# Expert stage of a hybrid decoder step: V products summed over four blocks, and a second group of 16 tokens by gathered rows

## The chip, the cores and the metric

The kernel runs on one core of a Trainium2 chip. The metric is device time of one execution in microseconds (us), lower is better. TensorE (PE, with its weight loads as PEld), VectorE (DVE), ScalarE (ACT), GpSimd (POOL) and the queue engine SyncE (SP) run side by side and wait for one another by semaphores.

## The reference, cut to what matters

One layer of a hybrid decoder (a recurrent branch and a differential attention, merged) ends in a mixer of single-neuron experts, for 512 prompt tokens and 8 sample tokens, 520 in all. Only this mixer changes:

```python
def peer_ffn(xn, lp):
    ...
    q = (x @ lp['peer_wq']).reshape(N, PEER_HEADS, 2, PEER_DHALF)
    s = jnp.einsum('nhcd,ckd->nhck', q, lp['peer_subkeys']).astype(F32)
    v1, i1 = lax.top_k(s[:, :, 0], PEER_TOPK)
    v2, i2 = lax.top_k(s[:, :, 1], PEER_TOPK)
    cand = (v1[..., :, None] + v2[..., None, :]).reshape(N, PEER_HEADS, PEER_TOPK * PEER_TOPK)
    sc, ci = lax.top_k(cand, PEER_TOPK)
    ...
    idx = e1 * N_KEYS + e2
    gate = jax.nn.softmax(sc, axis=-1)
    ...
        hid = jnp.einsum('td,thkd->thk', xb, u_tab[ib]).astype(F32)
        hid = jax.nn.gelu(hid, approximate=False) * gb
        return jnp.einsum('thk,thkd->td', hid.astype(xb.dtype), v_tab[ib])
```

Each token has 8 heads of 16 experts out of 128 x 128. An expert is a row of 1024 numbers in the table U and one in V: the token's product with U's row, through gelu and a gate, weighs V's row.

## The kernel before, in words

The kernel has two ways to an expert. For most tokens (DT = 376) it goes through the whole tables: block by block of 128 experts, hidden values of all 376 tokens, gelu, times a dense matrix of gates that is zero almost everywhere, times V. For the other 144 it gathers the rows that are chosen: 128 tokens ("sparse"), one token to a partition, 8 x 16 = 128 rows each for U and for V; and one group of 16 tokens ("wide"), with 8 heads x 16 tokens on the 128 partitions, 16 rows each. So 144 gathers of [128, 1024] for U, and after them 144 for V.

Four stages bear on the change. `peer_choose` makes queries and scores, takes the best 16 of each half and of their 256 sums for four units of tokens per head, and in a last round (h = PH) for the wide group. In between it computes hidden values of the first 24 blocks of U into a scratch tensor. `peer_spread` writes the dense matrix, 4 tokens a step (94 steps), and makes hidden values of 16 more blocks, 12 of them spread over 7 steps each. `peer_experts` goes over 64 pairs of blocks, and `store_rows` turns the sums back and writes them.

`peer_experts` is a pipeline with its order written out by hand on each engine. Products are made in three matmuls of single-precision values split into a high part (`UH`, `VH`, `GH`, `xh`: a cast on ScalarE) and the rest (`UL`, `GL`, `VL`, `xl`: a subtraction). In the step of pair m:

- TensorE: the U products of pair m+1 (`product_u`, 2 x 24 matmuls), then for n = 0..7 the V product of pair m and 128 output columns (`product_v`, 6 matmuls into one of three PSUM banks); ahead of every second one a quarter of the transposes of U for pair m+2 (`turn`, one PSUM bank).
- ScalarE: gelu (`gelu`), casts of V, of the gated values and of U (`cut_v`, `cut_g`, `cut_u`).
- GpSimd: the rest of V for pair m+1 (`rest_v`), the two rests of the gated values (`rest_g`), and then the gathers (`gather`) whose row buffer has come free; there are SLOTS = 10.
- VectorE: rows (`use_row`), up to three ahead of each of the two gates (`gate`); then the rests of U (`rest_u`) and the eight adds of V products to the sums in SBUF (`add`), with rows between.
- SP: loads of U, of the gates' matrix M and of V, two pairs ahead.

Of every three pairs one ("early") has its hidden values read back from scratch: no U products and no transposes. `share` sets how many rows a step uses, `until` counts them. TURN is the step without rows between those of U and those of V, where ScalarE applies gelu to the row products.

In `use_row` the 128 sparse rows have their other operand `pX` in PSUM. The wide group's is in SBUF, `xw` for U and `yw` for V.

Of the kernel before, what the change touches and what calls it, by code (L numbers as in the profile page):

```python
# [21 lines left out]
P = 128  # L22
# [8 lines left out]
WIDE = 16  # L31
DT = TQ - SPARSE - WIDE
UNITS = [(0, 125), (125, 125), (250, 126), (DT, SPARSE)]
SLOTS = 10
# [1885 lines left out]
SPREAD = [(0, 120), (120, 120), (240, 104), (344, 32)]  # L1920
# [34 lines left out]
def peer_choose(nc, c, xn, eT, rows_of, gate_of, hscr, ahead):  # L1955
# [9 lines left out]
    units = lambda h: UN if h < PH else 1  # L1965
    with Stage(nc, "pick") as s:
# [20 lines left out]
        Sw = s.sb("Sw", [P, 2, KEYS])  # L1987
        q16 = s.sb("q16", [P, 2, PH, WIDE])
        bestw = s.sb("bestw", [P, 1, TOPK])
        exw = s.sb("exw", [P, 1, 3, TOPK])  # L1990
        zw = s.sb("zw", [P, 1])
# [48 lines left out]
        def _(pe):  # L2040
# [42 lines left out]
            def score_wide():  # L2083
                for e in range(2):
                    last = nc.tensor.matmul(pS[0:w, 2 * UN + e, :], q16[:, e, :, :].rearrange("p h t -> p (h t)"), kT[:, e, :],
                                            start=True, stop=True)
                last.then_inc(scored, 1)
# [28 lines left out]
        def _(act):  # L2116
# [20 lines left out]
            def query(h, e):  # L2137
                q = 2 * h + e
                for a in range(2):
# [3 lines left out]
                    if a:  # L2143
                        sc(nc)(q16[:, e, h, :], acc[:, 1, h2 - WIDE:h2], ACT.Copy)
# [4 lines left out]
            def score(h):  # L2149
# [3 lines left out]
                if h == PH - 1:  # L2153
                    act.wait_ge(scored, PH + 1)
                    sc(nc)(Sw[:, :, :], pS[0:w, 2 * UN:2 * UN + 2, :], ACT.Copy).then_inc(copied, 1)
# [85 lines left out]
        def _(dve):  # L2241
# [40 lines left out]
            for h in range(PH + 1):  # L2282
# [8 lines left out]
                for js in ((0, 1), (2, 3)) if h < PH else ((0,),):  # L2291
# [7 lines left out]
                for e in range(2):  # L2299
# [6 lines left out]
            nc.vector.tensor_tensor(exw[:, :, 2, :], bestw[:, :, :], bestw[:, :, 0:1].to_broadcast([w, 1, TOPK]),  # L2306
# [14 lines left out]
            wide = slice(PH * TOPK, PH * TOPK + TOPK)  # L2321
            chain(nc.vector.tensor_reduce(zw[:, :], exw[:, :, 2, :], AX.X, ALU.add))
            chain(nc.vector.reciprocal(zw[:, :], zw[:, :]))
            nc.vector.tensor_scalar(gate_of[:, wide], exw[:, 0, 2, :], zw[:, 0:1], None, ALU.mult)
            chain(nc.vector.scalar_tensor_tensor(out=idf[:, 0:TOPK], in0=exw[:, 0, 0, :], scalar=float(KEYS), in1=exw[:, 0, 1, :],
                                                 op0=ALU.mult, op1=ALU.add))
            nc.vector.tensor_copy(rows_of[:, wide], idf[:, 0:TOPK])
# [152 lines left out]
def peer_experts(nc, ins, c, xn, xh, xl, mscr, mlast, acc, ys, xw, yw, rows_of, gate_of, spare, hid, hscr):  # L2480
# [4 lines left out]
    ND = KD  # L2485
    PERIOD = 6
    TURN = 2 + 5 * PERIOD
    KS = PH * TOPK
    K = KS + TOPK
    assert NB == 2 + 10 * PERIOD and EARLY == 2 * 20  # L2490
    uv = ins["peer_u"][0].rearrange("(a b) d -> a b d", b=KEYS)
    vv = ins["peer_v"][0].rearrange("(a b) d -> a b d", b=KEYS)
    with Stage(nc, "experts") as s:
        U = [s.sb(f"U{b}", [P, 2, D]) for b in range(2)]
        V = [s.sb(f"V{b}", [P, 2, D]) for b in range(2)]
# [3 lines left out]
        VH = [s.sb(f"VH{b}", [P, 2, D], F32R) for b in range(2)]  # L2499
        VL = [s.sb(f"VL{b}", [P, 2, D], F32R) for b in range(2)]  # L2500
        G = [s.sb(f"G{e}", [P, DT]) for e in range(2)]
        GH = [s.sb(f"GH{b}", [P, 2, DT], F32R) for b in range(2)]
        GL = [s.sb(f"GL{b}", [P, 2, DT], F32R) for b in range(2)]
# [5 lines left out]
        bank = lambda q, n: pV[(ND * q.off + n) % 3]  # L2509
        u_in, v_in, m_in = ([s.sem(f"{n}{b}") for b in range(2)] for n in ("u_in", "v_in", "m_in"))  # L2510
# [11 lines left out]
        class Pair:  # L2522


            def __init__(self, off, i=None):
                self.off, self.i, self.b = off, i, off % 2
# [11 lines left out]
            def ucount(self, per, n):  # L2538

                assert not self.early  # L2540
                return self.at(per * self.nth + n, per * (PERIOD - 2))

# [4 lines left out]
            def blocks(self):  # L2547

                if self.early:
                    return bass.ds(self.at(2 * self.nth, 2 * 2), 2)  # L2550
                return bass.ds(self.at(EARLY + 2 * self.nth, 2 * (PERIOD - 2)), 2)

# [477 lines left out]
```

## Time and profile before

| | |
|---|---|
| median of 3 runs | 2413.94 us (2412.62 to 2415.82) |
| profiled execution | 2407.35 us, span 2406.3 us |
| TensorE busy | 2208.5 us (92%), 17254 matmuls |
| weight loads busy | 2016.8 us (84%) |
| VectorE busy | 1663.2 us (69%) |
| ScalarE busy | 829.0 us (34%) |
| GpSimd busy | 934.7 us (39%) |

The span is the time from the first to the last instruction of the profiled execution. A busy share is a mean over stages with different limits; the experts take about the last 1040 us. The end of a matmul is modelled, so the distance from start to start tells its cost.

### The profile page before, as it was taken

What the parts mean: (1) busy time and instruction counts of PE and PEld (TensorE: products, weight loads), DVE (VectorE), ACT (ScalarE), POOL (GpSimd) and SP (SyncE); (2) the same over time, 40 slices, a digit from 0 to 9 for tenths busy, and PEclk for the clock granted to TensorE, in tenths of its full rate; (3) what the DMA queues carried; (4) which work ended last, traced back from release to release, by engine and by line L of the source; (5) the groups of instructions that cost most, each with busy time, mean ns of one, the idle gap of its engine ahead of it and who ended that gap; (6) DMA issues with size and microseconds to landing.
All of it is one profiled execution on the core that took longest, in us unless ns stands there. A gap on an engine that the chain in (4) does not pass through costs nothing. (4 is left out here: it accounts for less than half of the span.)

```text
span 2406.3 us, 45420 instructions
## 1 busy us (share of the span) xinstructions
PE 2208.5 (92%) x17254; PEld 2016.8 (84%) x17254; DVE 1663.2 (69%) x3400; ACT 829.0 (34%) x1482; POOL 934.7 (39%) x726
## 2 busy tenths in 40 slices
PE   8999898888698979998799799999999999999998
PEld 7899897666434969998688589999999999999997
DVE  6641674447772544998799267777787688888885
ACT  4222332224222223434577333333333233333331
POOL 3000000000230003665200257767767577777762
PEclk9999999879797989999999899999999999999999
DMA  4233002112584222332177978888887678988871
GB/s 125 63 110 98 4 4 70 53 64 71 160 301 135 80 77 85 96 96 93 64 191 189 288 279 306 298 312 312 292 310 289 244 274 324 341 306 329 333 271 36
DMA packets 256953, 443.51 MB, mean 184 GB/s; under 512 B 81600, under 2 KB 182395, under 8 KB 242076
## 3 DMA queue, kind: packets, MB, share of 16 engines
q1 hardware_dynamic: 206206, 261.41, 33.8%
q0 software_dynamic: 50176, 179.28, 19.7%
q8 instruction: 102, 1.67, 0.3%
q10 hardware_dynamic: 414, 0.69, 0.1%
q14 instruction: 55, 0.45, 0.1%
HBM read 399.02 MB, written 42.30 MB: 183 GB/s over the span
## 5 line engine op out<-in xcount | busy, mean ns | idle before, releaser
L2765 POOL TENSOR_TENSOR experts_VL<-experts_V,experts_VH 128x2048 fp32r<-128x2048 f32 x64 | 298.4, 4662 | 226.0 <-ACT experts_VH L2691 225.7
L2642 PE MATMUL experts_pV<-experts_GH,experts_VH 128*128 128x376 f32 x1024 | 360.1, 352 | 10.4 <-DVE keep_xT L2810 9.6
L2642 PE MATMUL experts_pV<-experts_GH,experts_VL 128*128 128x376 f32 x1024 | 343.7, 336 | 0.0
L2642 PE MATMUL experts_pV<-experts_GL,experts_VH 128*128 128x376 f32 x1024 | 342.5, 334 | 0.0
L2810 DVE TENSOR_TENSOR keep_xT<-experts_pV,keep_xT 128x376 f32<-128x376 f32 x512 | 272.9, 543 | 70.9 <-PE experts_pV L2642 70.8
L2629 PE MATMUL experts_pH<-keep_xl,experts_UH 128*128 128x376 f32 x704 | 236.9, 337 | 0.0
L2629 PE MATMUL experts_pH<-keep_xh,experts_UL 128*128 128x376 f32 x704 | 236.8, 336 | 0.0
L2629 PE MATMUL experts_pH<-keep_xh,experts_UH 128*128 128x376 f32 x704 | 236.2, 336 | 0.0
L2685 ACT ACTIVATE experts_UH<-experts_pU 128x512 fp32r<-128x512 f32 x176 | 105.3, 598 | 322.6 <-PE experts_pU L2617 322.6
L2642 PEld LDWEIGHTS experts_pV<-experts_GH,experts_VH 128*128 128x128 f32 x1024 | 194.7, 190 | 16.9 <-DVE keep_xT L2810 16.7
L1333 POOL IOTA att_dist<- 128x528 f32 x1 | 0.6, 572 | 511.4 <-POOLq L73 511.4
L2642 PEld LDWEIGHTS experts_pV<-experts_GL,experts_VH 128*128 128x128 f32 x1024 | 194.8, 190 | 0.0
L2642 PEld LDWEIGHTS experts_pV<-experts_GH,experts_VL 128*128 128x128 f32 x1024 | 194.0, 189 | 0.0
L2798 DVE TENSOR_TENSOR experts_UL<-experts_pU,experts_UH 128x512 fp32r<-128x512 f32 x176 | 121.3, 689 | 88.9 <-ACT experts_UH L2685 88.9
L2701 ACT ACTIVATE experts_pH<-experts_pH 128x376 f32<-128x376 f32 x88 | 41.2, 468 | 306.5 <-PE experts_pH L2629 306.5
L2629 PEld LDWEIGHTS experts_pH<-keep_xh,experts_UH 128*128 128x128 f32 x704 | 133.6, 190 | 0.0
L2629 PEld LDWEIGHTS experts_pH<-keep_xl,experts_UH 128*128 128x128 f32 x704 | 133.4, 189 | 0.0
L2629 PEld LDWEIGHTS experts_pH<-keep_xh,experts_UL 128*128 128x128 f32 x704 | 133.4, 189 | 0.0
L2761 POOL TENSOR_TENSOR experts_GL<-experts_G,experts_GH 128x376 fp32r<-128x376 f32 x128 | 130.8, 1043 | 4.9 <-ACT experts_GH L2707 4.9
L2617 PE MATMUL experts_pU<-keep_ident,experts_U 128*128 128x128 f32 x704 | 111.0, 282 | 20.8 <-DVE experts_UL L2798 18.6
L2187 POOL TENSOR_TENSOR pick_wl<-ahead_w,pick_wh 128x1024 fp32r<-128x1024 f32 x16 | 38.7, 2419 | 227.4 <-ACT pick_wh L2135 227.4
L2691 ACT ACTIVATE experts_VH<-experts_V 128x2048 fp32r<-128x2048 f32 x64 | 122.1, 1908 | 0.0
(487 smaller groups left out, 5664.9 us busy)
## 6 DMA issues: line engine op xcount, KB each, us to landing
experts_V<-in_peer_v SPq DMA_DIRECT2D x64, 1024.0 KB, 6.3
experts_U<-in_peer_u SPq DMA_DIRECT2D x44, 1024.0 KB, 8.7
experts_M<-scratch_gates SPq DMA_DIRECT2D x64, 344.0 KB, 3.0
keep_K<-in_cache_k SPq DMA_DIRECT2D x64, 256.0 KB, 4.0
keep_V<-in_cache_v POOLq DMA_DIRECT2D x64, 256.0 KB, 3.8
front_w<-in_w_in SPq DMA_DIRECT2D x30, 512.0 KB, 3.9
scratch_gates<-spread_M SPq DMA_DIRECT2D x2, 7680.0 KB, 36.7
ahead_U<-in_peer_u SPq DMA_DIRECT2D x24, 512.0 KB, 4.3
```

Of the source, the lines that this page charges most:

```text
L1333: nc.gpsimd.iota(dist[:, :], pattern=[[-1, WM]], base=META + 3 * P, channel_multiplier=1, allow_small_or_imprecise_dtypes=True).then_inc(b ...
L2187: nc.gpsimd.tensor_tensor(wl[q % 2][:, :, :], wt[q % 2][:, :, :], wh[q % 2][:, :, :].bitcast(F32), ALU.subtract).then_inc(wlow, 1)
L2617: last = nc.tensor.transpose(pU[:, k, :], U[q.b][:, e, (4 * a + k) * P:(4 * a + k + 1) * P], c["ident"][:, :])
L2629: last = nc.tensor.matmul(pH[e][:, 0:DT], u[e][:, k, :], x[:, k, :], start=(k == 0 and n == 0), stop=(k == KD - 1 and n == 2))
L2642: last = nc.tensor.matmul(bank(q, n)[:, 0:DT], l, r, start=(t == 0), stop=(t == 5))
L2685: sc(nc)(UH[e][:, 4 * a:4 * a + 4, :], pU[:, :, :], ACT.Copy).then_inc(u_hi, 1)
L2691: sc(nc)(VH[q.b][:, :, :], V[q.b][:, :, :], ACT.Copy).then_inc(v_hi, 1)
L2701: sc(nc)(pH[e][:, 0:DT], pH[e][:, 0:DT], ACT.Gelu).then_inc(gelued, 1)
L2761: nc.gpsimd.tensor_tensor(GL[q.b][:, e, :], G[e][:, :], GH[q.b][:, e, :].bitcast(F32), ALU.subtract).then_inc(g_lo, 1)
L2765: nc.gpsimd.tensor_tensor(VL[q.b][:, :, :], V[q.b][:, :, :], VH[q.b][:, :, :].bitcast(F32), ALU.subtract).then_inc(v_lo, 1)
L2798: nc.vector.tensor_tensor(UL[e][:, 4 * a:4 * a + 4, :], pU[:, :, :], UH[e][:, 4 * a:4 * a + 4, :].bitcast(F32), ALU.subtract).then_inc(u_l ...
L2810: nc.vector.tensor_tensor(acc[:, n, 0:DT], bank(q, n)[:, 0:DT], acc[:, n, 0:DT], ALU.add).then_inc(added, 1)
```

## The change

The tokens through the tables fall from 376 to 360 and a second wide group of 16 takes their place: 160 tokens by rows and 160 gathers for each of U and V (SLOTS 8). In the expert stage a step now makes half of the output columns for two pairs of blocks, 12 matmuls into one PSUM bank, so that a sum is added half as often; U products run two pairs ahead in place of one, V comes in halves of its columns into three buffers, with its rest written over it, and there are four buffers for the gated values. PSUM has two banks for V products and two for transposes. ScalarE's order is written out in place of a loop.

```diff
-WIDE = 16
-DT = TQ - SPARSE - WIDE
-UNITS = [(0, 125), (125, 125), (250, 126), (DT, SPARSE)]
-SLOTS = 10
+WIDE, WIDES = 16, 2
+DT = TQ - SPARSE - WIDES * WIDE
+UNITS = [(0, 120), (120, 120), (240, 120), (DT, SPARSE)]
+SLOTS = 8
...
-SPREAD = [(0, 120), (120, 120), (240, 104), (344, 32)]
+SPREAD = [(0, 120), (120, 120), (240, 88), (328, 32)]
...
-                for js in ((0, 1), (2, 3)) if h < PH else ((0,),):
+                for js in ((0, 1), (2, 3)) if h < PH else ((0, 1),):
...
-    PERIOD = 6
-    TURN = 2 + 5 * PERIOD
+    PERIOD = 12
+    EACH = PERIOD * 2 // 3
+    HALF = KD // 2
+    TURN = 31
...
-    K = KS + TOPK
+    K = KS + WIDES * TOPK
...
-        V = [s.sb(f"V{b}", [P, 2, D]) for b in range(2)]
+        V = [s.sb(f"V{b}", [P, 4, D // 2]) for b in range(3)]
...
-        pU = s.ps("pU", [P, 4, P])
+        pU = s.ps("pU", [P, 2, 4, P])
...
-        pV = [s.ps(f"pV{a}", [P, 512]) for a in range(3)]
+        pV = [s.ps(f"pV{a}", [P, 512]) for a in range(2)]
...
+        class Step:
...
+                self.off, self.i, self.b, self.half = off, i, off % 3, off % 2
+                self.pairs = [Pair(off - self.half + n, i) for n in range(2)]
...
+        def steps(eng, body):
+            body(Step(0), Pair(2), Pair(3))
+            with eng.Fori(0, 5) as i:
+                for off in range(1, 1 + PERIOD):
+                    body(Step(off, i), Pair(off + 2, i), Pair(off + 3, i))
+            body(Step(NB - 1), Pair(NB + 1), None)
...
-            return 0 if n == TURN or Pair(n + 1).early else 8 if Pair(n + 2).early else 6
+            return 0 if n == TURN else 3 if Pair(n + 2).early else 6 if n + 3 < NQ and Pair(n + 3).early else 5
...
-            if q.after(2):
-                sp.wait_ge(v_lo, q.count(1, -1))
-            sp.dma_start(V[k][:, :, :], vv[:, at, :]).then_inc(v_in[k], 16)
+
+        def load_v(sp, u, pairs):
+            k, half = u.b, slice(u.half * (D // 2), (u.half + 1) * (D // 2))
+            if u.i is not None or u.off >= 3:
+                sp.wait_ge(summed, u.count(4, -8))
+            for n, q in enumerate(pairs):
+                sp.dma_start(V[k][:, 2 * n:2 * n + 2, :], vv[:, q.blocks(), half]).then_inc(v_in[k], 16)
...
+            def body(m, q, r):
+                if r:
+                    load(sp, r)
+                u = Step(m.off + 2, m.i)
+                load_v(sp, u, u.pairs)
...
-            if q.uafter(1) or st >= 1:
-                pe.wait_ge(u_lo, q.ucount(4, st))
+            if q.uafter(1) or st >= 2:
+                pe.wait_ge(u_lo, q.ucount(4, st - 1))
...
+        def product_v(pe, m, i):
+            if i == 0:
+                pe.wait_ge(v_lo, m.count(1, 1))
+                if m.half == 0:
+                    pe.wait_ge(g_lo, m.count(2, 4))
...
+            pe.wait_ge(added, m.count(4, i + 1))
+            terms = [(v[m.b][:, 2 * n + e, i * P:(i + 1) * P], g[q.g][:, e, :]) for n, q in enumerate(m.pairs)
+                     for e in range(2) for v, g in ((VH, GH), (VH, GL), (VL, GH))]
             for t, (l, r) in enumerate(terms):
...
+                last = nc.tensor.matmul(pV[i % 2][:, 0:DT], l, r, start=(t == 0), stop=(t + 1 == len(terms)))
...
+            def body(m, q, r):
                 if not q.early:
                     product_u(pe, q)
...
+                for i in range(HALF):
+                    if r and not r.early:
+                        turn(pe, r, i)
+                    product_v(pe, m, i)
...
             for m in range(NB):
-                all_of(Pair(m + 1))
+                rest_v(pool, m + 1)
+                for e in range(2):
+                    rest_g(pool, Pair(m + 2), e)
                 for n in range(until(m) + SLOTS, min(2 * K, until(m + 1) + SLOTS)):
                     gather(pool, n)
...
-            x, y = (pX, pX) if n % K < KS else (xw, yw)
+            x = y = pX if n % K < KS else wide[(n % K - KS) // TOPK]
...
-                    for one in range(0 if q.early else 3):
+                    for one in range(0 if q.early else 2):
                         if mine:
                             use_row(dve, mine.pop(0))
                     gate(dve, q, e)
...
+                for i in range(HALF):
+                    if r and not r.early:
+                        rest_u(dve, r, i)
+                    add(dve, m, i)
+                    if mine:
                         use_row(dve, mine.pop(0))
...
-STORED = [(0, 112), (112, 112), (224, 112), (336, DT - 336)] + [(DT, SPARSE), (DT + SPARSE, WIDE)]
+STORED = [(0, 120), (120, 120), (240, 120)] + [(DT, SPARSE)] + [(DT + SPARSE + n * WIDE, WIDE) for n in range(WIDES)]
```

ScalarE does the same work per step in the same order, for pair m+2: gelu, `cut_v` of step m+1, `cut_g`, gelu, `cut_u` of pair m+3. The wide arrays of `peer_choose` (`Sw`, `q16`, `bestw`, `exw`, `zw`) get a second unit.

## Rows read from the trace of the kernel before

**Rows 1.** Page of the profile, its first line.

```profile
span 2406.3 us, 45420 instructions
```

**Rows 2.** Windows: length, busy us (x instructions) of PE, PEld, DVE, ACT, POOL, clock, DMA.

```profile
1410.00:1840.00 430.00, 430.00 (x2613) 425.16 (x2612) 339.90 (x617) 146.50 (x219) 307.11 (x216) 1.00 0.82 304
```

**Rows 3.** Timeline of TensorE: first and 25th matmul of two equal runs.

```profile
950.81 0.28 PE L2071 MATMUL pick_acc<-pick_xh,pick_wh 128*128 128x260 f32 x1
...
953.68 0.28 PE L2071 MATMUL pick_acc<-pick_xh,pick_wh 128*128 128x260 f32 x1
...
1569.65 0.34 PE L2629 MATMUL experts_pH<-keep_xh,experts_UH 128*128 128x376 f32 x1
...
1573.79 0.33 PE L2629 MATMUL experts_pH<-keep_xh,experts_UH 128*128 128x376 f32 x1
```

**Rows 4.** Groups by line, 1100 us on: count | busy us, mean ns | idle before, releaser.

```profile
L2765 POOL TENSOR_TENSOR experts_VL<-experts_V,experts_VH 128x2048 fp32r<-128x2048 f32 x64 | 298.4, 4662 | 226.0 <-ACT experts_VH L2691 225.7
L2642 PE MATMUL experts_pV<-experts_GH,experts_VH 128*128 128x376 f32 x1024 | 360.1, 352 | 10.4 <-DVE keep_xT L2810 9.6
...
L2810 DVE TENSOR_TENSOR keep_xT<-experts_pV,keep_xT 128x376 f32<-128x376 f32 x512 | 272.9, 543 | 70.9 <-PE experts_pV L2642 70.8
L2629 PE MATMUL experts_pH<-keep_xl,experts_UH 128*128 128x376 f32 x704 | 236.9, 337 | 0.0
...
L2771 POOL DMA_INDIRECT experts_row<-in_peer_v,keep_rows_of x86 | 82.4, 958 | 24.3 <-issue 22.9 <-DVE experts_pX L2829 0.2
```

**Rows 5.** Weight loads' waits (us, times, longest): 1410-2389, then 1840-1890 and 2300-2389.

```profile
PEld experts_pV L2642 <- DVE keep_xT L2810: 16.7, 22, 4.1
PEld experts_pU L2617 <- DVE experts_UL L2798: 15.4, 23, 4.8
...
PEld experts_pU L2617 <- DVE experts_UL L2798: 4.2, 2, 3.9
PEld experts_pV L2642 <- DVE keep_xT L2810: 3.8, 3, 3.0
...
PEld experts_pV L2642 <- DVE keep_xT L2810: 5.1, 4, 4.1
PEld experts_pU L2617 <- DVE experts_UL L2798: 5.1, 2, 4.8
```

**Rows 6.** Timeline of VectorE and of GpSimd about 1846: start us, us, instruction.

```profile
1845.26 1.22 DVE L2818 SCALAR_TENSOR_TENSOR experts_row<-experts_row,keep_xw 128x1024 f32<-128x1024 f32 x1
...
1846.40 5.61 DVE L2818 SCALAR_TENSOR_TENSOR experts_row<-experts_row,keep_xw 128x1024 f32<-128x1024 f32 x1
...
1845.46 5.46 POOL L2765 TENSOR_TENSOR experts_VL<-experts_V,experts_VH 128x2048 fp32r<-128x2048 f32 x1 [4.02 <-ACT experts_VH L2691]
```

**Rows 7.** Timeline of the spread stage's end: two steps of VectorE, one block of TensorE.

```profile
1326.27 0.68 DVE L2472 TENSOR_TENSOR spread_A<-keep_eT,keep_iota 128x512 f32<-128x512 f32 x1
...
1327.90 0.68 DVE L2472 TENSOR_TENSOR spread_A<-keep_eT,keep_iota 128x512 f32<-128x512 f32 x1
...
1331.53 5.22 PE L2404 MATMUL spread_pH<-keep_xn,spread_UT 128*128 128x376 f32 x16
```

**Rows 8.** Timeline of VectorE: the wide group's five maxima, first, and what follows.

```profile
1150.61 0.43 DVE L2248 MAX8 pick_bestw<-pick_cand 128x8 f32<-128x256 f32 x1
...
1153.18 0.17 DVE L2295 TENSOR_SCALAR pick_r<-pick_ci 128x16 uint32<-128x16 uint32 x1
```

**Rows 9.** Start: first two turns; gathers' landing (last number, us), 1410-2389 and 1360-1400.

```profile
1369.93 1.12 PE L2617 MATMUL experts_pU<-keep_ident,experts_U 128*128 128x128 f32 x4 [2.17 <-DMA experts_U<-in_peer_u]
1372.46 1.11 PE L2617 MATMUL experts_pU<-keep_ident,experts_U 128*128 128x128 f32 x4 [1.41 <-DVE experts_UL L2798]
...
experts_row<-in_peer_v,keep_rows_of POOLq DMA_INDIRECT x86, 9.1
...
keep_xn<-in_peer_u,keep_rows_of POOLq DMA_INDIRECT x4, 18.9
```

**Rows 10.** Page, DMA issues: count, KB each, median us from issue to landing.

```profile
experts_M<-scratch_gates SPq DMA_DIRECT2D x64, 344.0 KB, 3.0
```

More of the change, by code:

```diff
@@ L2083, in score_wide @@
             def score_wide():
-                for e in range(2):
-                    last = nc.tensor.matmul(pS[0:w, 2 * UN + e, :], q16[:, e, :, :].rearrange("p h t -> p (h t)"), kT[:, e, :],
-                                            start=True, stop=True)
+                for n in range(WIDES):
+                    for e in range(2):
+                        last = nc.tensor.matmul(pS[0:w, 2 * UN + 2 * n + e, :], q16[:, e, n, :, :].rearrange("p h t -> p (h t)"),
+                                                kT[:, e, :], start=True, stop=True)
                 last.then_inc(scored, 1)
@@ L2624, in product_u @@
                     pe.wait_ge(x_lo, KD)
+                if not q.after(1):
+                    pe.wait_ge(x_rows, 3 + e)
                 if q.after(1):
@@ L2631, in product_u @@
                 last.then_inc(hidden, 1)
-        def product_v(pe, q, n):
-            if n == 0:
-                pe.wait_ge(v_lo, q.count(1, 1))
-                pe.wait_ge(g_lo, q.count(2, 2))
-            if not q.after(1) and n < 2:
-                pe.wait_ge(x_rows, n + 1)
-            pe.wait_ge(added, q.count(ND, n + 1))
-            terms = [(v[q.b][:, e, n * P:(n + 1) * P], g[q.b][:, e, :]) for e in range(2) for v, g in ((VH, GH), (VH, GL), (VL, GH))]
+        def product_v(pe, m, i):
[3 more added lines that the diff above has]
+                    pe.wait_ge(g_lo, m.count(2, 4))
+            if m.i is None and m.off == 0 and i < 2:
+                pe.wait_ge(x_rows, i + 1)
+            pe.wait_ge(added, m.count(4, i + 1))
+            terms = [(v[m.b][:, 2 * n + e, i * P:(i + 1) * P], g[q.g][:, e, :]) for n, q in enumerate(m.pairs)
+                     for e in range(2) for v, g in ((VH, GH), (VH, GL), (VL, GH))]
             for t, (l, r) in enumerate(terms):
-                last = nc.tensor.matmul(bank(q, n)[:, 0:DT], l, r, start=(t == 0), stop=(t == 5))
+                last = nc.tensor.matmul(pV[i % 2][:, 0:DT], l, r, start=(t == 0), stop=(t + 1 == len(terms)))
             last.then_inc(summed, 1)
@@ L2824, in use_row @@
                     dve.wait_ge(own, 2)
-                    nc.vector.memset(pX[:, :], 0.0).then_inc(own, 1)
-                    dve.wait_ge(own, 3)
+                    for total in [pX] + wide:
+                        nc.vector.memset(total[:, :], 0.0).then_inc(own, 1)
+                    dve.wait_ge(own, 3 + WIDES)
                 else:
@@ L2833, in _ @@
         def _(dve):
-            dve.sem_inc(added, 3)
-            nc.vector.tensor_copy(yw[:, :].rearrange("p (k h t) -> p k h t", k=KD, h=PH),
-                                  xn[:, :, DT + SPARSE:TQ].unsqueeze(2).to_broadcast([P, KD, PH, WIDE])).then_inc(x_each, 1)
+            dve.sem_inc(added, 2)
+            for n in range(WIDES):
+                mine = slice(DT + SPARSE + n * WIDE, DT + SPARSE + (n + 1) * WIDE)
+                nc.vector.tensor_copy(wide[n][:, :].rearrange("p (k h t) -> p k h t", k=KD, h=PH),
+                                      xn[:, :, mine].unsqueeze(2).to_broadcast([P, KD, PH, WIDE])).then_inc(x_each, 1)
             for k in range(KD):
@@ L2889, in _ @@
                     pe.wait_ge(copied, n - 3)
[L2890 removed]
+                if j > OWN:
                     pe.wait_ge(heads, 1)
[L2892 removed]
+                    nc.tensor.matmul(pt[n % 4][0:w, :, :], head[:, :], wide[j - OWN - 1][:, 512 * half:512 * half + 512].rearrange("p (q d) -> p q d", q=4),
                                      start=True, stop=False)
@@ L2986, in hybrid_step @@
         ys = g.sb("ys", [P, D])
-        yw = g.sb("yw", [P, D])
+        wide = [g.sb(f"wide{n}", [P, D]) for n in range(WIDES)]
         with ExitStack() as inner:
```

266 lines of the change are left out of this document (129 added, 137 removed).

## Prediction

> **What bounds the kernel now.** I read the windows first, then the run of equal matmuls in the timeline, the groups by line, the waits of TensorE, and last the timelines of the places where it waits. The span is 2406.3 us [rows 1]; the profiled execution took 2407.35 us, so 1.05 us lie around it. The other runs have a median of 2413.94 us, 6.6 us more. I make the sum against 2407.35 and then add the 6.6 us, since what is asked for is a median of such runs. About 0.2% (5 us) is what a measurement of this kernel tells from no change.
>
> From about 1407 us to 2389 us the experts run, and there TensorE is the bound: in the 430 us from 1410 it is never idle and does 2613 matmuls at the full clock, while VectorE is busy for 340 us and GpSimd for 307 us [rows 2]. What such a matmul costs isn't its listed duration (its end is modelled) but the distance to the next start. Of 24 in a row with 376 columns the first starts at 1569.65 and the 25th at 1573.79, which is 172.5 ns each; with 260 columns it is 950.81 to 953.68, or 119.6 ns [rows 3]. So a column costs 52.9/116 = 0.456 ns, and the rest (about 1 ns) nothing that matters.
>
> The stage makes 3 x 1024 matmuls for V and 3 x 704 for U, 5184 in all [rows 4]. The weight loads wait 16.7 + 15.4 = 32.1 us for VectorE from 1410 on, and 18.2 us of these (4.2 + 3.8 + 5.1 + 5.1) lie in two short stretches, 1840 to 1890 and 2300 to 2389 [rows 5]. These are the steps in which VectorE uses the 16 rows of the wide group, with both inputs in SBUF. A row takes 1.22 us; the one that starts at 1846.40, just after GpSimd began the low part of V at 1845.46, takes 5.61 us and ends with it [rows 6]. The gate and the adds queued behind it come late and TensorE stops. This happens four times: 18.2/4 = 4.55 us each.
>
> **The change, part by part.**
>
> *Columns.* 16 columns fewer in all 5184 matmuls: 16 x 0.456 = 7.3 ns each, 37.8 us. This is on the path. If a floor held the spacing at 172.5 ns it would be nothing, but 119.6 ns at 260 columns shows no floor near [rows 3]. I take -37.8.
>
> *V products over four blocks.* Twelve matmuls go into a bank before it is added, so 512 adds of 0.543 us become 256 [rows 4]: VectorE loses 139 us of work. The number of V matmuls stays. TensorE has two banks in place of three, but each holds a product of 12 x 165 ns = 2.0 us, so an add may be late by about 2.0 us where it was 3 x 1.03 less its own; the transposes get a second bank, so they no longer wait for the rest just before. The 32.1 - 18.2 = 13.9 us of waits outside the wide stretches are adds and rests that come late behind rows [rows 5]; with half the adds I take all of them to go. If none goes it is 0.
>
> *Loads and buffers.* V comes as halves, in runs of 2 KB, and its load now waits until the buffer's last products, three steps back, are summed, so it starts a whole step ahead of its cast. The gates' matrix has runs of 1.3 KB and its 344 KB land in 3.0 us [rows 10]; 1 MB at that rate is 9 us. ScalarE wants the half a whole step later, 10 us for the shortest step, so it is covered; without that cover it would be a stall of a few us in one step of three. On SP the load of V stands behind those of U and the gates and ahead of the next U, whose buffer is free a step early. ScalarE's and GpSimd's order keeps cast, gate, rest; only the pair is one further ahead. The wait of ScalarE for the last of the first 160 rows stays where it was, ahead of a step in which VectorE uses none; were the rows late there, the gelu behind it would be. In place of 288 gathers there are 320; one takes 0.96 us and some 0.3 us of issue [rows 4], 40 us more on GpSimd. Three steps have three rests of V at 4.66 us [rows 4], six of the gates (360 columns against 2048, so some 1 us each) and 16 gathers at 1.26 us, 40 us together. TensorE has some 43 us for them: 108 products of 48 matmuls at 165.2 ns over 64 pairs make 40.2 us for three, and the transposes some 3 (the 982 us of the stage less 5088 matmuls and the waits leave 72 us for 64 pairs). It fits with 3 us to spare; I take 0.
>
> *Wide rows.* 64 in place of 32, in some 12 steps in place of 6. I go by the timeline: a row that starts while the rest of V runs waits for its end, up to 4.6 us [rows 6]. Before, the third row after a gate met it; now there are two ahead of each gate, and in that timeline the second started at 1845.26, 0.2 us before GpSimd. So the second gate is mostly spared, and the rows after the adds meet the tail of the rest, 1 to 4 us, of which TensorE sees what is above the 2 us in hand. I take 1.3 us a step, 16 us, between 0 and 12 x 4.55 = 55 us. Against the 18.2 us of now that is -2 (bounds -18 and +37).
>
> The page "SBUF — State Buffer" of the Trainium skill, section "Who interferes with whom", says that a VectorE instruction with two SBUF inputs and a GpSimd one that reads SBUF block each other, and that issue order decides who waits. The 5.61 us row agrees. By that rule alone every step with such rows is exposed, and the term would be 55 us, the first rival's, where the order of starts in the timeline gives 16.
>
> *Choice of experts.* The last round has two units in place of one. Its list of five maxima takes 1150.61 to 1153.18 for one unit [rows 8]; the second runs beside it and costs between 0 and 2.57 us, I take half, and 0.5 us for the wider compare and look-up. -> +1.8 us.
>
> *Spread.* 90 steps in place of 94. Where no hidden values are made, a step is 1327.90 - 1326.27 = 1.63 us of VectorE [rows 7], and the remainder after 12 blocks of 7 falls from 10 steps to 6: -6.5 us. The 16 blocks each have 16 matmuls in 5.22 us at 376 columns [rows 7]: 16/376 less is 0.2 us each, -3.2 us in all; the last stores of the matrix start earlier by the same. -9.7 (bounds -6 and -12).
>
> *Start and end of the stage.* Three pairs are turned before the first V product where it was two, but a turn no longer waits for the last: they were 2.53 us apart [rows 9], and with two banks the second starts at once. I work out 8 us of bubble in place of 14 and take half the gain, -3 (bounds -6 and +2, if the loads, which land late there, bind). The store writes one 16-token tile more in place of the 40-token one, with four more matmuls: +1.
>
> Sum: -37.8 - 13.9 - 2 + 1.8 - 9.7 - 3 + 1 = -63.6; 2407.35 - 63.6 = 2343.7, and 2343.7 + 6.6 = **2350** in the runs.
>
> **The rivals.**
>
> *The wide rows pay in full.* If each of 12 steps loses 4.55 us, 55 us stand in place of 16: 2350 + 39 = 2389. For it: rows are 0.1 us further apart in the second half because each waits for the one before it, so the 0.2 us of lead is thin. Against: only the third row was caught before.
>
> *The gathers land too late (slower).* Eight row buffers in place of ten. A gather is issued once the row eight before is used, at the end of GpSimd's step, and lands 9.1 us later [rows 9]. In a full step of 17.6 us GpSimd comes to its gathers some 13.4 us in (half a U product 4.0, gelu and cast of V 2.7, the rest 4.7, two short rests 2.0); the first of these serves the third row of the next step, which is used 5.3 us into it, behind the first gate. That is 9.5 us later, so there is 0.4 us, and some 2 us more before the second gate is late. At the start of the stage, with the queues full, landing took 18.9 us [rows 9]. Every us above 11.5 would cost 1 us in each of 20 rounds of three steps: break-even is 63.6/20 = 3.2 us more, 14.7 us. At 16 us the time is 2350 + 90 = 2440. Against: the gathers are spread over all three steps now, and the stage's bytes grow by 5%.
>
> *The spacing doesn't follow the columns.* Then 37.8 us are missing: 2388.
>
> *All stalls go.* The 16 us vanish: 2334.
>
> **How the numbers follow.** Forecast (2340 to 2362) 0.60; stalls all gone 0.12; wide rows in full or half 0.17; gathers late 0.07, of which half over 2414; spacing 0.04. The range 2332 to 2389 leaves out the late gathers and the edges. Faster by over 0.2%: 0.94; within 0.02; slower 0.04.
>
> **What would show it.** U and V matmuls 165 ns apart; 256 adds; the wait of V's loads for VectorE near 16 us, all in the steps with wide rows; long row operations (over 4 us) after adds and not ahead of a gate; the stage's start near 1356 us. Wrong would be: a step that waits for a gather or a V load in every round; GpSimd without idle time; TensorE below the full clock.

## Result, and the profile after

The changed kernel takes 2386.78 us (median of 4 runs, 2383.17 to 2393.31) against 2414.01 us (2412.62 to 2415.82): ratio 0.9886, 95% interval 0.9861 to 0.9912. That is 27 us faster where 64 were forecast; the time lies at the upper end of the range.

The profiled execution is the slowest of the four (2393.31 us). Of the 2392.2 us span below, 10.7 us are no part of the change: the stages ahead of the choice of experts, whose code is the same, ended at 901.7 us where they had ended at 891.0; in the other profiled executions of this study they end anywhere from 891 to 910 us. So I compare stage by stage: choice 272.4 us before and 273.2 after, spread 195.3 and 189.3, experts 1025.5 and 1003.1, store 13.3 and 16.0. The expert stage is where the forecast missed: -22.4 us in place of -56.7.

The page's first line and the windows of the two halves and of the stretch between them (columns as in [rows 2]):

```profile
span 2392.2 us, 44686 instructions
...
1410.00:1840.00 430.00, 418.90 (x2604) 415.78 (x2603) 320.00 (x543) 145.86 (x220) 324.26 (x229) 0.98 0.89 324
1840.00:1890.00 50.00, 43.02 (x256) 42.55 (x255) 39.12 (x49) 13.44 (x23) 43.39 (x25) 0.90 0.71 252
1890.00:2300.00 410.00, 399.79 (x2493) 395.96 (x2491) 319.95 (x381) 139.82 (x210) 317.91 (x222) 0.99 0.91 332
```

Before, TensorE was busy for all of the 430 us from 1410 [rows 2]. Now it is idle for 11 us of them, and the granted clock is 0.98 (1.00 is the upper level, 2.4 GHz). VectorE has 20 us less to do in that stretch, and the DMA share is 0.89 for 0.82.

The steps that went as forecast are read in the timeline (two neighbouring U products begin 3.94 us apart: 24 matmuls of 164.2 ns, [rows 3]; the spread's last two steps and a block, [rows 7]) and in the groups by line [rows 4]:

```profile
1715.10 0.33 PE L2654 MATMUL experts_pH<-keep_xh,experts_UH 128*128 128x360 f32 x1
1719.04 0.33 PE L2654 MATMUL experts_pH<-keep_xh,experts_UH 128*128 128x360 f32 x1
...
1329.86 0.69 DVE L2474 TENSOR_TENSOR spread_A<-keep_eT,keep_iota 128x512 f32<-128x512 f32 x1
1331.49 0.69 DVE L2474 TENSOR_TENSOR spread_A<-keep_eT,keep_iota 128x512 f32<-128x512 f32 x1
1335.12 5.01 PE L2406 MATMUL spread_pH<-keep_xn,spread_UT 128*128 128x360 f32 x16
```

```profile
L2669 PE MATMUL experts_pV<-experts_GH,experts_VH 128*128 128x360 f32 x1024 | 350.5, 342 | 2.2 <-DVE keep_xT L2840 2.2
L2794 POOL TENSOR_TENSOR experts_VL<-experts_V,experts_VH 128x2048 fp32r<-128x2048 f32 x64 | 298.8, 4669 | 130.3 <-ACT experts_VH L2717 129.8
L2840 DVE TENSOR_TENSOR keep_xT<-experts_pV,keep_xT 128x360 f32<-128x360 f32 x256 | 135.8, 531 | 92.8 <-PE experts_pV L2669 86.1
```

The V products wait 2.2 us for sums where they had waited 9.6 [rows 4]: that step holds. What TensorE waits for now is in the chain of waits, 1410 to 2389 us (the rows that answer to [rows 5]):

```profile
PEld experts_pH L2654 <- issue: 24.3, 8, 7.3
PE experts_pH L2654 <- DVE experts_UL L2827: 13.0, 4, 7.0
PEld experts_pU L2640 <- DVE experts_UL L2827: 12.3, 6, 4.8
PE experts_pU L2640 <- DVE experts_UL L2827: 10.6, 4, 4.5
PE experts_pH L2654 <- issue: 8.9, 4, 2.6
```

Two causes are mixed here. "Issue" means that no wait which the profile shows ended last. Four of these waits stand ahead of the first U product after TensorE's loop begins again, at 1602, 1778, 1975 and 2150 us. About the first of them the windows are (the last stretch is undisturbed):

```profile
1597.40:1599.50 2.10, 2.02 (x13) 1.72 (x11) 0.90 (x3) 0.60 (x1) 1.79 (x2) 1.00 0.89 336
1599.50:1602.00 2.50, 0.21 (x1) 0.22 (x2) 2.50 (x4) 0.00 (x0) 1.87 (x2) 0.93 1.00 293
1602.00:1605.50 3.50, 3.50 (x13) 3.50 (x14) 0.27 (x2) 0.00 (x0) 0.00 (x0) 0.56 0.92 332
1606.00:1616.00 10.00, 10.00 (x62) 10.00 (x62) 5.57 (x11) 4.38 (x7) 6.11 (x3) 1.00 0.74 272
```

TensorE stands for 2.5 us, and for the 3.5 us after that the granted clock is 0.56, so mostly the lower level of 1.2 GHz: ten matmuls come 0.30 us apart and not 0.165, another 1.6 us. The same follows the returns at 1778 and 2150 us (0.65 and 0.63 in 3.5 us, after 2.2 and 2.6 us idle). Behind the one at 1975, where TensorE was idle for 1.8 us, the granted clock stays at 1.00.

The second cause is in the stretches with wide rows. Timelines of VectorE and GpSimd, to be read beside [rows 6]:

```profile
1801.03 1.22 DVE L2848 SCALAR_TENSOR_TENSOR experts_row<-experts_row,keep_wide 128x1024 f32<-128x1024 f32 x1
1803.46 7.20 DVE L2848 SCALAR_TENSOR_TENSOR experts_row<-experts_row,keep_wide 128x1024 f32<-128x1024 f32 x1
1815.59 7.16 DVE L2848 SCALAR_TENSOR_TENSOR keep_xn<-keep_xn,keep_wide 128x1024 f32<-128x1024 f32 x1
1859.15 6.89 DVE L2848 SCALAR_TENSOR_TENSOR experts_row<-experts_row,keep_wide 128x1024 f32<-128x1024 f32 x1 [5.33 <-DMA experts_row<-in_peer_u,keep_rows_of]
...
1803.14 4.61 POOL L2794 TENSOR_TENSOR experts_VL<-experts_V,experts_VH 128x2048 fp32r<-128x2048 f32 x1
1807.70 1.86 POOL L2790 TENSOR_TENSOR experts_GL<-experts_G,experts_GH 128x360 fp32r<-128x360 f32 x2
1816.15 4.61 POOL L2794 TENSOR_TENSOR experts_VL<-experts_V,experts_VH 128x2048 fp32r<-128x2048 f32 x1
```

The row at 1803.46 begins 0.3 us after the rest of V and does not get done until that and the two short rests behind it are over: 7.2 us, of which some 6.0 are waiting, where I had bounded the wait at 4.6. In a step without U products GpSimd's gathers end late (the last one at 1803.13), so the rest of V falls on the rows behind the sums of the next step. VectorE is then late, and the row at 1815.59, right behind a first gate, meets the next rest as well. In two places (1859.15, and 2315.22 with 2.1 us) a wide row also waits for its gather, 5.33 us in the first.

To size both, I took for each product the distance from its first start to the next product's first start, less the median in that kernel for the same kind of product between the same kinds of neighbours; what is over 0.15 us counts as loss, the slow clock included. (What every pair of a kind loses is in the median and doesn't show; in the start, where a kind has few pairs, the figure is rough.) So reckoned, TensorE loses 31.5 us in the stage before and 59.5 after: 14.4 at the four returns of the loop, 9.1 ahead of 1410 us and 36.0 elsewhere. Of these 36.0 us 34.5 lie in steps with wide rows, and 32.0 of them in just four steps (9.3, 9.8, 6.4 and 6.5), each right behind a step without U products.

### The profile page after: what moved, and what is told of

It is laid out like the page before. It is cut to its first block and busy times, and to the rows that moved or that the text cites. A ratio compares the mean times of both kernels' runs of the same rounds, so it can differ in the third digit from the quotient of the medians.

```text
span 2392.2 us, 44686 instructions
## 1 busy us (share of the span) xinstructions
PE 2177.6 (91%) x17246; PEld 1997.6 (84%) x17246; DVE 1606.9 (67%) x3201; ACT 821.3 (34%) x1476; POOL 985.8 (41%) x758
## 5 line engine op out<-in xcount | busy, mean ns | idle before, releaser
L2669 PE MATMUL experts_pV<-experts_GH,experts_VH 128*128 128x360 f32 x1024 | 350.5, 342 | 2.2 <-DVE keep_xT L2840 2.2
L2669 PE MATMUL experts_pV<-experts_GH,experts_VL 128*128 128x360 f32 x1024 | 335.2, 327 | 0.0
L2669 PE MATMUL experts_pV<-experts_GL,experts_VH 128*128 128x360 f32 x1024 | 335.0, 327 | 0.0
L2654 PE MATMUL experts_pH<-keep_xh,experts_UH 128*128 128x360 f32 x704 | 235.4, 334 | 21.9 <-DVE experts_UL L2827 13.0
L2654 PE MATMUL experts_pH<-keep_xh,experts_UL 128*128 128x360 f32 x704 | 234.6, 333 | 0.0
L2654 PE MATMUL experts_pH<-keep_xl,experts_UH 128*128 128x360 f32 x704 | 233.9, 332 | 0.0
L2840 DVE TENSOR_TENSOR keep_xT<-experts_pV,keep_xT 128x360 f32<-128x360 f32 x256 | 135.8, 531 | 92.8 <-PE experts_pV L2669 86.1
L2835 DVE TENSOR_TENSOR experts_G<-experts_pH,experts_M 128x360 f32<-128x360 f32 x128 | 66.0, 529 | 116.9 <-issue 64.1
L2727 ACT ACTIVATE experts_pH<-experts_pH 128x360 f32<-128x360 f32 x88 | 40.0, 455 | 298.0 <-PE experts_pH L2654 298.0
L2790 POOL TENSOR_TENSOR experts_GL<-experts_G,experts_GH 128x360 fp32r<-128x360 f32 x128 | 130.6, 1039 | 20.0 <-ACT experts_GH L2733 20.0
L2827 DVE TENSOR_TENSOR experts_UL<-experts_pU,experts_UH 128x512 fp32r<-128x512 f32 x176 | 120.2, 686 | 21.9 <-ACT experts_UH L2711 21.5
## 6 DMA issues: line engine op xcount, KB each, us to landing
experts_U<-in_peer_u SPq DMA_DIRECT2D x44, 1024.0 KB, 12.5
```

The costliest lines, as they stand in the source:

```text
L2654: last = nc.tensor.matmul(pH[e][:, 0:DT], u[e][:, k, :], x[:, k, :], start=(k == 0 and n == 0), stop=(k == KD - 1 and n == 2))
L2669: last = nc.tensor.matmul(pV[i % 2][:, 0:DT], l, r, start=(t == 0), stop=(t + 1 == len(terms)))
L2727: sc(nc)(pH[e][:, 0:DT], pH[e][:, 0:DT], ACT.Gelu).then_inc(gelued, 1)
L2790: nc.gpsimd.tensor_tensor(GL[q.g][:, e, :], G[e][:, :], GH[q.g][:, e, :].bitcast(F32), ALU.subtract).then_inc(g_lo, 1)
L2827: nc.vector.tensor_tensor(UL[e][:, 4 * a:4 * a + 4, :], pU[:, a, :, :], UH[e][:, 4 * a:4 * a + 4, :].bitcast(F32), ALU.subtract).then_inc( ...
L2835: nc.vector.tensor_tensor(G[e][:, :], pH[e][:, 0:DT], M[q.b][:, e, :], ALU.mult).then_inc(gated, 1)
```

## Experiments

Theory A: the loop's returns and the wide rows make up the missing gain. Rivals: late gathers, a crowded DMA, or a cost of the new order itself. Each kernel was timed beside the kernel before on the same chip. The losses in the table are reckoned as above.

| kernel | us | ratio (95%) | loss: start, returns, rest |
|---|---|---|---|
| before | 2414 | 1 | 0.4, 0, 31.1 |
| changed | 2386.8 | 0.9886 (0.9861 to 0.9912) | 9.1, 14.4, 36.0 |
| 1 loop written out | 2371.6 | 0.9812 (0.9788 to 0.9837) | 7.1, 0, 37.7 |
| 2 wide rows on PSUM | 2351.2 | 0.9737 (0.9715 to 0.9758) | 8.7, 12.7, 1.5 |
| 3 both of these | 2340.7 | 0.9686 (0.9661 to 0.9710) | 7.4, 0, 1.5 |
| 4 order alone | 2429.4 | 1.0059 (1.0035 to 1.0082) | 4.9, 28.1, 21.9 |
| 5 sizes alone | 2429.4 | 1.0069 (1.0043 to 1.0094) | 1.0, 0, 90.7 |
| 6 wide rows placed | 2344.2 | 0.9721 (0.9692 to 0.9751) | 5.6, 11.8, 3.8 |
| 7 jump announced | 2372.9 | 0.9825 (0.9803 to 0.9848) | 8.5, 0, 36.4 |
| 8 before, loop of 12 | 2439.2 | 1.0102 (1.0077 to 1.0127) | 0.3, 20.6, 30.6 |
| 9 placed and announced | 2335.7 | 0.9672 (0.9650 to 0.9693) | 7.5, 0, 2.3 |
| 10 order alone, announced | 2395.5 | 0.9912 (0.9895 to 0.9930) | 4.1, 1.6, 19.8 |
| 11 sizes alone, rows on PSUM | 2374.5 | 0.9831 (0.9807 to 0.9854) | 0.6, 0, 37.7 |

**1. TensorE's loop written out.**

```diff
-            steps(pe, body)
+            for m in range(NB):
+                body(Step(m), Pair(m + 2), Pair(m + 3) if m + 3 < NQ else None)
```

> The changed kernel with TensorE's loop of five turns of twelve steps written out; SyncE keeps its loop, and nothing else differs. In the changed kernel's trace TensorE loses 2.5 and 1.6 us, 2.3 and 1.6, 1.9, 2.8 and 1.6 at the four places where the loop begins again (1597, 1774, 1971 and 2145 us), put down to issue: 14 us in all. Theory A (the jump back to the head of a loop costs TensorE some 3.5 us a time here): the four stalls go, and the time falls by 10 to 14 us, to 2373 to 2377 (ratio to the kernel before 0.983 to 0.985). Rival B (something that ends at the same steps holds TensorE, and issue is a wrong name for it): the stalls stay where they are, 2387 (0.989). Rival C (fetching the code is what costs, and straight code must be fetched too): stalls of the same sum elsewhere, 2387.

Measured 2371.6 us, 15 less than the changed kernel. A holds. Rival C falls too: nearly as many packets of code are fetched (43 from 1410 to 2300 us, 53 with the loop), but in straight code TensorE doesn't wait for them.

**2. Wide rows on the PSUM tile.**

```diff
-            x = y = pX if n % K < KS else wide[(n % K - KS) // TOPK]
+            x = y = pX
```

> The changed kernel, but the 32 gathered rows of each phase that belong to the two wide groups read and write the PSUM tile of the 128 tokens in place of their own SBUF tiles; the sums of the 32 wide tokens, and those of the 128, are not those of the reference. Counts of instructions, gathers and waits stay. Theory A (rows with both operands in SBUF meet VectorE against GpSimd, and this costs TensorE 20.6 us in the first phase and 15.2 in the second): those rows take 1.2 us each wherever they stand, no row of 5 to 7 us is left, and the time falls by 28 to 36 us, to 2351 to 2359 (0.974 to 0.977). Rival B (late gathers are the cause, and a slow row is only late): stalls at 1858 and after stay, the time falls by under 12 us, to 2375 or more.

Measured 2351.2 us, 36 less. No row takes over 1.3 us, and TensorE no longer stands at 1858: the gather of that row was itself late because slow rows freed their buffers late. Rival B falls. The 1.5 us that are left lie in the step behind TURN, in which no row is wide, and stand there in the changed kernel too (at 1908 us).

**3. Both.**

> Both edits in one: TensorE's steps written out, and the wide rows on the PSUM tile (their sums and those of the 128 tokens are not the reference's). If the two losses are separate, the gains add: 42 to 50 us off the changed kernel, 2337 to 2345 (0.968 to 0.971), and TensorE's stalls in the expert stage fall from 59 to some 12 us (9 of them in the start). If one loss only hides the other, the gain is that of the larger one alone, 2351 to 2359.

Measured 2340.7 us: 46 less, and the single gains are 15 and 36. The losses are separate and add up to within 5 us.

**4. The order alone.** The changed kernel with `WIDES = 1`, the sizes of before in UNITS and SPREAD, and STORED fitted to 376 tokens; the 8 row buffers stay.

> One part alone: the new order of the expert stage (V products of four blocks, loop of twelve steps, 8 row buffers, split loads) with the sizes of before: 376 columns, one wide group, 144 rows a phase. Theory A: the 14 us of V waits go, 14 us at the loop's four returns come, one late gather (up to 7 us) comes, and the wide rows cost what they did before (18 us): within 6 us of before, 2408 to 2420 (0.998 to 1.003). Theory of the forecast (the order costs nothing and saves 13.9): 2398 to 2402 (0.994).

Measured 2429.4 us, 14 slower than before and beyond both expectations. The returns of the loop cost 28 us here, 7 each, twice what they cost in the changed kernel. About the first of them the windows show the same two parts, a halt and then a low clock:

```profile
1610.80:1613.40 2.60, 0.27 (x2) 0.00 (x0) 2.30 (x4) 0.00 (x0) 0.94 (x1) 1.00 0.90 293
1613.50:1617.20 3.70, 3.63 (x12) 3.64 (x13) 0.43 (x2) 0.00 (x0) 0.00 (x0) 0.55 0.98 371
```

At each of the four returns a second halt, of 1.5 to 2.9 us, follows some 6 us later inside the same U product. Why it does here and not in the changed kernel stays open.

**5. The sizes alone.** The changed kernel with the expert stage of before, given two wide groups and 10 row buffers:

```diff
-    K = KS + TOPK
+    K = KS + WIDES * TOPK
...
-            x, y = (pX, pX) if n % K < KS else (xw, yw)
+            x = y = pX if n % K < KS else wide[(n % K - KS) // TOPK]
```

> The other part alone: 360 columns, two wide groups and 160 rows a phase, in the expert stage's order of before (V products block by block, two loops of six steps, 10 row buffers). Theory A: columns 38 us less, spread 6 less, choose and store 3 to 4 more, and twice as many wide rows cost twice the 18 us of before: 20 to 25 us under before, 2390 to 2395 (0.990). Theory of the forecast (the wide rows cost no more than before): 45 us under before, 2370 (0.981). No code is fetched for TensorE inside its loops, and there is no stall at their returns.

Measured 2429.4 us, 17 slower than before: my theory failed here. I had taken twice 18 us for twice the wide rows and forgotten the work of VectorE that the new order removes (run 11 tells the two apart). The waits of TensorE, 1410 to 2389 us, against [rows 5]:

```profile
PEld experts_pU L2620 <- DVE experts_UL L2805: 48.9, 33, 6.9
PE experts_pU L2620 <- DVE experts_UL L2805: 37.2, 13, 6.6
PEld experts_pV L2647 <- DVE keep_xT L2817: 30.4, 31, 4.3
PE experts_pV L2647 <- DVE keep_xT L2817: 20.9, 23, 4.0
```

The weight loads' 32.1 us have become 79.3. With 512 sums and 320 rows VectorE has less slack to catch up after a slow row; this run alone doesn't show that.

**6. Wide rows placed.** The order of the rows in a phase is free. By the trace of the changed kernel a row overlapped GpSimd's tensor operations never in the first three places of a step ahead of one without U products, and in 1 of 20 behind the first sum of a step without them; in other places it did in up to all cases. `col` gives the 32 wide rows those places:

```diff
+                    free = j == 0 if Pair(m + 2).early else j < 3 and m + 3 < NQ and Pair(m + 3).early
...
-            x = y = pX if n % K < KS else wide[(n % K - KS) // TOPK]
+            h = col[n]
+            x = y = pX if h < KS else wide[(h - KS) // TOPK]
```

> The changed kernel with the gathered rows of a phase in another order: the 32 wide ones are not the last of the phase but stand where GpSimd was at no tensor operation in the changed kernel's trace (ahead of the first gate and between the gates of a step before one without U products, and behind the first sum of a step without U products), the 128 others in the places left. Computation complete. Theory A (a wide row is slow only where it meets GpSimd's operations): all wide rows take about 1.2 us, and the time falls by 28 to 36 us, to 2351 to 2359 (0.974 to 0.977), as without any. Rival B (a row on SBUF tiles is slow wherever it stands): 32 rows a phase at 4 us and more, 2380 or more. Rival C (the places fill with delay so that some meet): 2360 to 2375.

Measured 2344.2 us, 43 less than the changed kernel and more than the 28 to 36 expected; by the ratios it can't be told from run 2. The wide rows' durations (ns: least, median, longest), first in the changed kernel:

```profile
L2848 DVE SCALAR_TENSOR_TENSOR experts_row<-experts_row,keep_wide x16: 1209/1216/7197, 1771.5 to 1870.3; 128x1024 f32<-128x1024 f32 x16
L2860 DVE SCALAR_TENSOR_TENSOR keep_wide<-experts_row,keep_xn,keep_wide x16: 1267/1276/7210, 2257.0 to 2341.5; 128x1024 f32<-128x1024 f32 x16
```

and with the rows placed:

```profile
L2873 DVE SCALAR_TENSOR_TENSOR keep_wide<-experts_row,keep_xn,keep_wide x32: 1274/1276/2135, 1876.4 to 2268.4; 128x1024 f32<-128x1024 f32 x32
L2861 DVE SCALAR_TENSOR_TENSOR experts_row<-experts_row,keep_wide x19: 1212/1217/1223, 1476.9 to 1812.5; 128x1024 f32<-128x1024 f32 x19
```

Same rows, same tiles, none of 5 to 7 us. The longest, 2.1 us at 1876.41, is the only one of the 64 that overlaps a rest of V, and TensorE loses 2.3 us there: the price lies in the meeting alone. The page "SBUF — State Buffer" of the Trainium skill, section "Who interferes with whom", says that a VectorE instruction with two SBUF inputs contends with a GpSimd one that reads SBUF; the 7.2 us rows that became 1.2 us ones agree.

**7. The jump announced.** One instruction more in a turn, a hint for the branch at the head of the body:

```diff
-            with eng.Fori(0, 5) as i:
+            with nc.Fori(0, 5, engines=bass.OrderedEngineSet([eng.engine]), hint_back_edge=eng is nc.tensor) as i:
```

> The changed kernel with one more instruction a turn in TensorE's loop: an announcement of the jump back at the head of the body, 12 steps ahead of it. Body, loop and all else as in the changed kernel. Theory A1 (the loop's head is no longer held when it comes round, and TensorE waits until it is fetched): the stalls at the four returns shorten to under 1 us, the code is still fetched in every turn (11 packets), and the time falls by 8 to 15 us, to 2372 to 2379 (0.982 to 0.985). Theory A2 (the jump costs by itself): no change, 2387 (0.989).

Measured 2372.9 us, 14 less: as much as writing the loop out. From 1600 to 1774 us, about a turn, the code is still fetched:

```profile
q8 instruction: 10, 0.16, 0.4%
```

So neither the jump nor the fetching costs by itself. What fits all of it is that without the hint the head of the loop is not at hand when it comes round.

**8. The kernel before, with TensorE's loop of twelve steps.**

```diff
-            for lo, hi in ((0, 5), (5, 10)):
-                with eng.Fori(lo, hi) as i:
-                    for off in range(2, 2 + PERIOD):
+            for lo, hi, step in ((0, 10, 2),) if eng is nc.tensor else ((0, 5, 1), (5, 10, 1)):
+                with eng.Fori(lo, hi, step) as i:
+                    for off in range(2, 2 + step * PERIOD):
```

> The kernel before with one thing altered: TensorE's two loops of five turns of six steps are one loop of five turns of twelve. No instruction of a step differs. Theory A (a body of twelve steps is too long to be held and is fetched in each turn): some 11 packets of code a turn where there were none, 3 to 7 us of stall and low clock at each of four returns, 12 to 28 us slower, 2427 to 2443 (1.005 to 1.012). Rival (only the new order's steps stall there): 2415 (1.000), no packets in the loop.

Measured 2439.2 us, ratio 1.0102. So the loss belongs to the length of the body and not to the new order's steps. The DMA queues (packets, MB, share) show why. The kernel before, 1545 to 1815 us, in its loop of six steps:

```profile
q1 hardware_dynamic: 15744, 40.70, 42.6%
q0 software_dynamic: 11636, 42.36, 40.6%
q14 instruction: 4, 0.03, 0.0%
```

One turn of the changed kernel, 1597 to 1774 us:

```profile
q0 software_dynamic: 8940, 32.56, 50.9%
q1 hardware_dynamic: 15301, 26.88, 41.4%
q8 instruction: 11, 0.18, 0.4%
q14 instruction: 4, 0.03, 0.0%
```

and 1600 to 1774 us of the kernel before with the longer loop, most of a turn of some 190 us:

```profile
q8 instruction: 10, 0.16, 0.3%
```

A body of six steps turns without any packet on q8; one of twelve brings 0.16 to 0.18 MB of code in every turn. Queue q8 is silent in the first although VectorE and GpSimd run straight code there, so I read it as TensorE's; no row names its engine.

**9. Rows placed and jump announced**, the edits of 6 and 7 together.

> Both remedies in the changed kernel: the wide rows placed where GpSimd is at no tensor operation, and the announcement at the head of TensorE's loop. Computation complete. If the two losses are separate, as in the run without both, the gains add: 10 to 15 us under the 2344 of the placed rows alone, 2329 to 2335 (0.965 to 0.968), and TensorE's stalls in the stage are down to some 10 us, most of them in the start. If one hides the other: 2344.

Measured 2335.7 us, 51 less than the changed kernel and 78 less than before; under run 6 it is 8.5, a little short of the 10 to 15 expected. TensorE is idle in neither half:

```profile
1410.00:1840.00 430.00, 430.00 (x2716) 428.01 (x2715) 320.01 (x567) 151.97 (x229) 352.63 (x244) 1.00 0.93 338
1890.00:2300.00 410.00, 410.00 (x2588) 408.16 (x2587) 322.75 (x399) 145.43 (x217) 340.86 (x237) 1.00 0.93 341
```

With more bytes a second than in the changed kernel (338 for 324 GB/s) and the same eight row buffers TensorE waits for nothing there: neither the crowded DMA nor the buffers were a cause.

**10. The order alone, announced.**

> The new order alone (376 columns, one wide group, 144 rows) with the announcement of the jump back. Theory A (the order itself is worth what the forecast put on it, and its loop ate that): the 28 us at the four returns go, 2398 to 2405 (0.993 to 0.996). Rival (the order has some other cost): 2410 or more, with stalls at other places.

Measured 2395.5 us, ratio 0.9912. The order by itself is worth some 19 to 21 us, a little more than the forecast's 13.9, once its loop no longer eats it.

**11. The sizes alone, wide rows on the PSUM tile.**

> The sizes alone in the order of before (360 columns, 160 rows a phase), with the wide rows on the PSUM tile (the sums of the 32 wide tokens and of the 128 are not the reference's). Theory A (of the 92 us that TensorE waits in the sizes alone, some 55 come from rows that meet GpSimd, and some 21 from VectorE being full, with twice the sums of the new order beside more rows): the stalls of the two wide stretches shrink by 50 to 60 us, the waits of each step elsewhere stay (21 us), 2370 to 2380 (0.982 to 0.986). Rival B (VectorE's load alone makes the waits): under 20 us come back, 2410 or more. Rival C (without the slow rows there is no wait in this order either): 2360 or less.

Measured 2374.5 us: 55 of the 2429.4 come back, and A's smaller waits stay in each step, for example

```profile
PEld experts_pU L2620 <- DVE experts_UL L2805: 25.5, 30, 3.8
PEld experts_pV L2647 <- DVE keep_xT L2817: 15.1, 23, 0.7
```

So in the old order the second wide group costs mostly by meetings: 53 of the 90.7 us of loss. The 37.7 us left are waits for sums and rests late behind rows; in the new order with the rows on PSUM they are 1.5 (run 3).

## Why the prediction was wrong in size

Two steps failed. The new order's own cost was put at nothing, without a look at the length of TensorE's loop: its returns cost 14.4 us. And the term of the wide rows was mis-sized: 16 us in the sum, 34.5 measured. Run 9, which takes both away, needs 2335.7 us, and the sum without its 16 us for wide rows gives 2334; so the rest of the sum holds as a whole, with the columns 4 us short and the new order a few us better (run 10). Of the signs of being wrong that it named, one came: the granted clock was 0.98 from 1410 to 1840 us.

- **Columns: right.** U and V matmuls are 164.9 ns apart on average, forecast 165.2. Before they were 171.5 on average (172.5 was one run of 24), so the term is 6.6 ns x 5184 = 34 us and not 37.8.
- **V products over four blocks: the gain was right, its cost was missed.** The waits for sums fell to 2.2 us, and run 10 gives the order 19 to 21 us. But the text costed loads, banks, sums and gathers of the new order and passed over the loop's length. The body of TensorE's loop went from six steps to twelve, which its code shows and which I read only as a matter of buffers. The four returns cost 14.4 us, and experiments 1, 7 and 8 show this cause by three different edits.
- **Wide rows: mis-sized, 16 us forecast, 34.5 measured** (and some 23 in the kernel before by the same reckoning, where its waits gave 18.2). Not each of 12 steps pays 1.3 us, nor the rival's 4.55: four steps pay 8 us on average and the others at most 1.3. Three things failed. First, the step said that the second gate is mostly spared since GpSimd starts 0.2 us after the row, and that only a third row had been caught. Both rest on the one timeline of [rows 6], from the first half. In the second half of that same trace the second row behind a first gate was caught, in both places; here the second of two rows begins at 2345.64 and takes 5.64 us:

```profile
2344.26 7.02 DVE L2829 SCALAR_TENSOR_TENSOR keep_yw<-experts_row,keep_xn,keep_yw 128x1024 f32<-128x1024 f32 x2
...
2345.61 4.59 POOL L2765 TENSOR_TENSOR experts_VL<-experts_V,experts_VH 128x2048 fp32r<-128x2048 f32 x1 [7.20 <-ACT experts_VH L2691]
```

  Rows stand 1.38 us apart there and 1.14 in the first half, 0.24 more and not the 0.1 of the text, and the lead of 0.2 us is gone. Nor does a lead always protect: in the changed kernel the row at 1815.59 is recorded 0.56 us ahead of the rest at 1816.15 and still takes 7.16 us; why, stays open. Second, GpSimd's 3 us to spare were reckoned over three steps; the step without U products is too short for its gathers, the next rest comes late, and VectorE, late too, meets the one after it at the gate. Third, a row that meets GpSimd waited for up to three of its operations in a row (6.0 us), not for the rest of V alone; its own 1.2 us come on top, as they did at 1846.40, which ends 1.1 us behind the rest and not with it [rows 6]. Of the forecast's sign for it, long rows after sums and none ahead of a gate, the second half was wrong: 1815.59 lies ahead of one.
- **Loads, buffers, gathers: right at nothing.** V's halves land in 8.4 us, U in 12.5 and M in 5.6 (3.0 before, [rows 10]), all hidden from 1410 us on. The gathers' rival did not come: the late gathers of wide rows went when the slow rows went (2, 6, 9).
- **Choice, spread, start, store: nearly right.** +0.8 (forecast +1.8), -6.0 (-9.7; the last step of VectorE is 8 us earlier relative to the stage's start, but the blocks behind it take 2 us more to end), -3 in the start as forecast (the first V product 47.9 us into the stage for 43.1, with one U product of 7.9 us more ahead of it), +2.7 (+1). The start's figure came out partly by luck: from 1364 to 1420 us TensorE's waits for rests fell from 9.6 to 3.6 us as reckoned, but those for loads of U rose from 2.2 to 7.9.

In the stage, 14 us at the returns and 13 to 18 more for the wide rows (as the kernel before is put at 23 or at 18.2 there) are 27 to 33 of the 34 us between -56.7 and -22.4. The rival nearest in time, wide rows in full at 2389, was nearest by accident: it had their price some 20 us too high and the loop's not at all. And the sum treated the parts as independent. Sizes alone cost 17 us and the order alone 14, yet together they gain 27, 58 us from the sum. By the table 45 of these are waits outside the start and the returns (the sizes add 60 us to them in the old order, 90.7 for 31.1, and 14 in the new one, 36.0 for 21.9), where the new order spares VectorE some 137 us of sums; 14 are the returns (28.1 and 14.4), whose difference stays open.

## What to carry to other kernels

When an edit lengthens the body of an engine's loop, look at the instruction queues in the profile. Here a silent queue went with free returns and packets in each turn with halts, until a hint at the head of the body or straight code took the halts away. When work with two operands in SBUF must run beside GpSimd, don't cost its meetings from one timeline: tabulate where in each kind of step GpSimd is at no tensor operation, and put the work there. A part that loses alone can be the one that makes room for another, so two parts need a run with both.

## What was not expected of the hardware

- TensorE's loop of six steps ran for 270 us without a packet on q8; with the loop of twelve that queue brought 0.16 to 0.18 MB a turn, and TensorE lost 1.9 to 4.2 us at each return before its first matmul, in two kernels with different steps (after, and run 8). One hint a turn took the halts away (2386.8 to 2372.9 us).
- A halt of 2 to 3 us can cost more than itself: the granted clock was 0.56 and 0.55 in the 3.5 us and 3.7 us behind two of them, 1.6 us more for the ten to twelve matmuls done in that time. Behind the halt at 1975 us, 1.8 us idle, it stayed at 1.00.
- A VectorE row with two SBUF operands that met GpSimd's rest of V lasted through that and the two short rests behind it: 7.20 us (1803.46) where a row alone takes 1.22.
